# A trunk of convolution, gated linear attention and PEER experts: other buffers for U and V, other places for gathered rows, and an earlier hand-over in the first norm and the last sums

### Which function is being tuned?

```python
def _layer(x, conv_state, gla_state, ...):
    h = _rmsnorm(x, norm1_g)
    zc, zq, zk, zv, zr, za, zga, zgb = _split_cols(h @ w_in)
    a_out, conv_new = _conv_branch(zc, ...)      # glu, depthwise conv of 31 taps, layer norm, silu, projection
    o, gla_new = _gla_recurrence(q, k, v, lg, gla_state)
    ...
    merged = jax.nn.sigmoid(zga) * a_out + jax.nn.sigmoid(zgb) * b_out
    x = x + merged @ w_mix_out
    x = x + _peer(_rmsnorm(x, norm2_g), peer_wq, peer_k1, peer_k2, peer_u, peer_v)

def _peer(h, wq, k1, k2, u_tab, v_tab):
    ...                                          # 8 heads, the best 16 of 16384 experts for each token
    act = jax.nn.gelu(jnp.einsum('tkd,td->tk', u_tab[eb], hb))
    return jnp.einsum('tk,tkd->td', gb * act, v_tab[eb])
```

### What does the change do?

U and V loads take the buffer whose last load is the oldest, where they took load number modulo 3 or 4, and SyncE no longer waits for `gm_ready` ahead of load 259. The budget of rows goes from 4.1 to 3.65 for each block of V, from 13.0 to 16.0 in the first group's queries, and from 7.2 to 4.8 in the gap `r3` of the second group's heads. Two gaps of 2.4 are new in the second group's layer norm. In the first norm the last four k-tiles of squares are summed by TensorE with a matrix of ones, not reduced by VectorE first. The last sums wait for a half of a token tile, not for the whole.

```diff
@@ slots of the U and V loads
             lent = 2 * G_AT - 2 <= m < 2 * NB + 3
-            s = m % 3 if lent else m % 4
+            s = 3 if m == 2 * NB + 3 else min(range(3 if lent else 4), key=lambda i: last_in.get(i, i - 4))
             lay_in.append(last_in.get(s))
@@ tensor: norm1
-                for i in range(4):
+                for i in range(4 if g else 2):
                     pe.wait_ge(*sums_ready.at("ms1", g, i))
                     last = pe.matmul(bank[:, 0:N[g]], ones, x_sums[g][:, i, :], start=(i == 0), stop=(i == 3))
+                if g == 0:
+                    pe.wait_ge(*sq1_ready.at(0, 3))
+                    for k in range(12, 16):
+                        pe.matmul(bank[:, 0:PT], ones, sq1[0][:, k, :], start=False, stop=False)
+                    pe.wait_ge(*sums_ready.at("ms1", 0, 2))
+                    last = pe.matmul(bank[:, 0:PT], ones, x_sums[0][:, 2, :], start=False, stop=True)
@@ tensor: the last blocks of V
                     for half in range(2):
                         last = v_product(b, half, t)
-                ps_done.on(last, "tile", t)
+                        if b == NB - 1:
+                            ps_done.on(last, "tile", t, half)
@@ vector
             def x_row_sums(g):
-                for i in range(4):
+                for i in range(3 + g):
...
-                    spare((h, "r3"), 7.2)
+                    spare((h, "r3"), 4.8)
...
             def layer_norm(g):
                 n = N[g]
+                if g:
+                    spare(("ln", 0), 2.4)
                 dve.wait_ge(*sqln_ready.at(g))
...
                 dve.wait_ge(*tails_stored.at(g, HEADS - 1))
+                if g:
+                    spare(("ln", 1), 2.4)
                 merge_b(g, 0)
...
-                    spare((g, hd, "wq"), (13.0, 12.0)[g])
+                    spare((g, hd, "wq"), (16.0, 12.0)[g])
...
-                paced(work, 4.1)
+                paced(work, 3.65)
...
             for t in range(2):
-                dve.wait_ge(*ps_done.at("tile", t))
                 for q in range(4):
                     cols = slice(512 * q, 512 * q + 512)
+                    dve.wait_ge(*ps_done.at("tile", t, q // 2))
@@ scalar: layer_norm serves the new places
+                if g:
+                    serve(("ln", 0))
                 sqln_ready.on(fn(sq_ln[g], conv[g], ACT.Square), g)
...
+                if g:
+                    serve(("ln", 1))
@@ sync
                 if m == 2 * NB + 3:
                     sp.wait_ge(*ps_done.at("g", PT // 4 - 1))
-                    sp.wait_ge(*gm_ready.at(PT // 4 - 1))
                 uv_load(m)
```

### What does the profiler show before the change?

The page is one execution under the profiler, slowest core; times in us unless marked ns, Lnnn a source line. Parts: engine busy times, 40 slices in busy tenths (PEclk is TensorE's granted clock), DMA queues, the critical chain, the costliest instruction groups (busy, mean ns, idle before and its releaser), DMA issues.

```text
span 4699.0 us, 47163 instructions
## 1 busy us (share of the span) xinstructions
PE 4618.4 (98%) x18646; PEld 3349.0 (71%) x18646; DVE 2705.2 (58%) x4672; ACT 542.8 (12%) x1254; POOL 940.5 (20%) x691
## 2 busy tenths in 40 slices
PE   8999999999999999999999999999999999999999
PEld 7888888888757576667777778888888844434444
DVE  4433500027668697745555548885888855565551
ACT  1111200000111111010000111111322200000000
POOL 1000000000122323113443322222333322222220
PEclk9999999999999999999999999999999999999999
DMA  4434444545668779759998788889999999999994
GB/s 173 137 133 146 167 152 144 196 150 185 239 242 322 288 266 361 243 215 362 359 367 350 293 337 308 326 324 334 363 359 354 357 370 411 387 415 416 414 394 150
DMA packets 260176, 1352.19 MB, mean 288 GB/s; under 512 B 45666, under 2 KB 45922, under 8 KB 135667
## 3 DMA queue, kind: packets, MB, share of 16 engines
q1 hardware_dynamic: 166098, 665.98, 39.5%
q0 software_dynamic: 93856, 683.19, 36.8%
HBM read 1308.38 MB, written 40.16 MB: 287 GB/s over the span
## 4 chain that ended last, share of the span: by engine, by line
PE 89%; DMA 9%; DVE 2%; issue 0%; ACT 0%; SPq 0%; DVEq 0%; ACTq 0%
PE ps L373 39%; PE ps L670 17%; PE ps L689 7%; PE pm L689 7%; DMA RA<-in_peer_v 5%; PE ps L587 5%; PE ps L526 5%; DMA RA<-in_uT 2%; PE pm L430 1%; PE ps L595 1%; PE ps L534 1%; PE ps L681 1%; PE ps L481 1%; PE pm L474 1%; DVE CUR L890 1%; DMA out<-BIG 1%
## 5 line engine op out<-in xcount | busy, mean ns | idle before, releaser
L373 PE MATMUL ps<-X,BIG 128*128 128x320 f32 (+1 forms) x5632 | 1397.4, 410 | 0.5 <-ACT X L1719 0.5
L373 PEld LDWEIGHTS ps<-X,BIG 128*128 128x128 f32 x5632 | 1070.2, 191 | 311.6 <-issue 8.0
L670 PE MATMUL ps<-X,RA 128*128 128x256 f32 x4096 | 900.2, 380 | 8.2 <-DMA RA<-in_uT 7.8
L670 PEld LDWEIGHTS ps<-X,RA 128*128 128x128 f32 x4096 | 771.2, 190 | 117.9 <-DMA RA<-in_uT 15.1
L890 DVE SCALAR_TENSOR_TENSOR CUR<-RING,wexp,CUR 128x2048 f32<-128x2048 f32 x288 | 676.7, 2350 | 256.2 <-DMA RING<-in_peer_v,table 143.5
L884 DVE CUSTOM_DVE_ANT_0 RING<-RING,CUR 128x2048 f32<-128x2048 f32 x286 | 652.1, 2289 | 266.3 <-DMA RING<-in_peer_u,table 136.6
L1910 POOL DMA_INDIRECT RING<-in_peer_u,table x222 | 324.0, 1460 | 1046.5 <-DVE hidden L884 612.4
L1910 POOL DMA_INDIRECT RING<-in_peer_v,table x224 | 344.5, 1538 | 861.7 <-DVE CUR L890 701.0
L689 PE MATMUL ps<-RA,BIG 128*128 128x512 f32 x1024 | 487.6, 599 | 22.1 <-DMA RA<-in_peer_v 20.4
L689 PE MATMUL pm<-RA,BIG 128*128 128x512 f32 x1024 | 480.6, 592 | 1.3 <-DVE BIG L1385 1.3
L689 PEld LDWEIGHTS ps<-RA,BIG 128*128 128x128 f32 x1024 | 189.1, 190 | 286.1 <-issue 201.3
(11 more groups left out here) (298 smaller groups left out, 3160.2 us busy)
## 6 DMA issues: line engine op xcount, KB each, us to landing
BIG<-in_w_in_b SPq DMA_DIRECT2D x128, 1024.0 KB
RA<-in_uT SPq DMA_DIRECT2D x256, 512.0 KB
RA<-in_peer_v SPq DMA_DIRECT2D x256, 512.0 KB
BIG<-in_w_gb_b SPq DMA_DIRECT2D x32, 1024.0 KB
BIG<-in_w_ga_b SPq DMA_DIRECT2D x32, 1024.0 KB
BIG<-in_w_gla_o_b SPq DMA_DIRECT2D x32, 1024.0 KB
BIG<-in_w_mix_b SPq DMA_DIRECT2D x32, 1024.0 KB
BIG<-in_w_q_b SPq DMA_DIRECT2D x32, 1024.0 KB
```

Source lines behind the costliest of these rows:

```text
L373: last = pe.matmul(bank[:, 0:n], w(k, j * P, P), src[:, k, 0:n], start=(k == 0), stop=(k == kt - 1))
L670: last = pe.matmul(bank[:, 0:PT], half_slot[slot_of[m]][:, k % 8, :], h2T[1][:, k, 0:PT], start=(k == 0), stop=(k == KT - 1))
```

### What were the times without the change?

| | before |
|---|---|
| median of 3 runs | 4711.29 us (4703.56 to 4713.14) |
| the profiled execution | 4700.95 us, its span 4699.0 us |
| TensorE busy | 4618.4 us, 98% |
| VectorE busy | 2705.2 us, 58% |
| ScalarE busy | 542.8 us, 12% |
| DMA moved | 1352.19 MB, mean 288 GB/s |
| stage V | about 3774 us to 4689 us of the span |

### What happened to the run time?

About level: a run takes 0.44% less time than it did.

| | before | after |
|---|---|---|
| median | 4708.25 us (8 runs, 4703.16 to 4713.68) | 4691.46 us (8 runs, 4681.45 to 4698.15) |
| ratio to before | | 0.9956, 95% interval 0.9944 to 0.9968 |
| the profiled execution | 4700.95 us, span 4699.0 us | 4687.73 us, span 4685.6 us |
| TensorE busy | 4618.4 us | 4609.4 us |

The changed kernel is faster by 16.8 us in the medians, and by 15 to 26 us by the interval of the ratio.

A forecast was written before the change was run, and what follows sets the result against it. TensorE is busy 98% of the span, so only its 81 us of idle time could be won. V's buffers 3.25, first norm 1.5, end 1.24 and gap r3 1.3 sum to 7.3 us, so 4704 us, range 4693 to 4715.

The forecast's parts named there:

- the gap r3: Second group's heads: two rows instead of four free VectorE 4.8 us earlier; of 1.9 us key waits, 1.3 us is won.
- TensorE's 81 us of idle time: Whole kernel: TensorE is busy 98% of the span, so only its idle time, 81 us in all, can be won.
- The start of V: Entering V, load 260 goes to buffer 1, left 3.4 us earlier, not buffer 0; the first wait, 3.25 us, goes.
- The end: Last sums: two of the four run before TensorE stops, 1.24 us won.
- The first norm: First norm: one of four reductions leaves VectorE, 1.86 us; TensorE gets four short products; about 1.5 us net.
- The budgets that do nothing: First group's queries and V: 13.0 and 16.0 both give one pair; 3.65 leaves V's order of rows as it was.
- The rival that was named as strongest: V: six more rows bring seven further waits, 11 us; transfer alignment as much again, 4722 us; slower by over 0.2%: 0.09.

### Why was the prediction wrong, and where it was right?

**The main cause.** In the second group's heads, a sample state is stored to make room for the next but three, and TensorE needs that later one 10.45 us after the store is issued (1555.42 to 1565.87 us before, the latter being the start of its wait). Four gathered rows in the gap r3, just ahead, set four buffers free, and GpSimd issued four gathers of 1 MB in the ten us before the first store (from 1545.29 us). Beside them that store took 7.4 to 8.9 us and its reload 4.2 to 4.5 us, together more than 10.45 us. TensorE waited 1.2 to 2.7 us in each of the four heads, and in two of them its granted clock fell to 1.2 GHz around the wait; in the four traces with four rows in r3 it fell so around 10 of the 16 waits. The change lets two rows through, the store lands after 3.1 to 3.5 us, the reload is issued 4.2 us behind the store's issue, and both costs go. With this one number changed, 7.2 to 4.8, the kernel took 4691.5 us against 4710.8 us, 19.3 us less, as much as the whole change brought (16.8 us in the medians; interval 15 to 26 us).

**It is the gathers and not VectorE's time.** With idle work of 4.98 us put on VectorE in the place of the two rows, the kernel was still 19.8 us faster. With three rows in place of four it was 19.4 us faster: in the second head the reload was issued 6.2 us behind the store and landed 3.8 us later, 10.0 us in all, just in time. By the number of rows in r3, four, three or two, that first store took 7.4 to 9.0 us, 5.6 to 6.2 us, or 2.8 to 4.3 us. Number and nearness of the gathers changed together, so their shares are not told apart. The Trainium skill, page DMA: Bandwidth & Descriptors, section "Issuing engines are not separate DMA queues", states that DMAs started by any engine end up on the same 16 DMA engines and interleave. This case agrees: the same store of SyncE took 7.8 us with four gathers of GpSimd issued in the ten us before it, the last of them 2.4 us before, and 3.5 us with two, the last 6.6 us before.

**The step that failed: the gap r3 was priced at 1.3 us and is worth about 19 us.** The forecast saw that 7.2 lets four rows through and 4.8 only two, but asked only when VectorE comes free, and so counted only the 1.9 us for which TensorE waited for the keys. The line beside it, 7.4 us of waiting for the states, was left out, though the chain of waits of before has a store of 7.8 us and a reload of 4.5 us in that place. What an earlier or a fewer row makes GpSimd start was not asked.

**The second miss: idle time is not all that can be won.** The forecast took TensorE's 81 us of idle time as the bound, and gave no price to the clock. The four traces with four rows in r3 have 23.9, 44.4, 47.8 and 34.1 us at the lower clock in the second group's heads, a mean of 37.6 us; the four with three or two rows have 10.2, 3.4, 10.2 and 6.8 us, a mean of 7.7 us. Half of the difference, 14.9 us, is what products at half speed cost at most. The mean wait for states and keys in the heads, 7.9 and 1.9 us in the former, became 2.5 us of waits for VectorE in the latter, 7.3 us less. The sum, 22.2 us, stands beside the 21.4 us by which these heads became shorter (823.7 to 802.3 us in the mean). The Trainium skill, page TensorE: Matmul & The Clock Gate, section "HAM oscillation — how this bites in real kernels", tells of a kernel whose waits for DMA bring the clock down time and again, and counts half of the time at the lower level as the loss. This case agrees: behind a wait of 2.84 us four products took 3.67 us where they otherwise take 1.93 us. The clock's part was only taken from traces; no run changed the clock with the waits left as they were. It fell for a few us in traces without the waits too.

**The start of V: right in mechanism, 3.25 us forecast, 5.1 us in the traces.** The forecast was that load 260 no longer goes to the buffer used last. It had the other buffer left 3.4 us earlier; it was three products of 1.72 us, and load 260 was issued 10.6 us after V's first product before and 5.45 us after it in the changed kernel. With the new rule the first 26.7 us of V take 21.6 us, in all three traces that have it; the extra is the lower clock behind the old wait (in the trace of before the clock was at the lower level for 3.4 us there). Yet with the buffers changed alone the median moved by only 1.6 us, and the interval, 9 us faster to 6 us slower, cannot tell 5 us from nothing.

**The end: right.** 1.24 us forecast. From TensorE's last product to the end of the span it was 9.8 us and is 8.6 us.

**The first norm: 1.5 us forecast, 0.3 us between the two traces.** The projections began at 28.98 us and begin at 28.69 us; in the traces with the norm unchanged they begin between 28.23 and 30.03 us, so 0.3 us cannot be told from chance. The reduction that went was worth 1.86 us, but the four products that took its place occupy 3.62 us, and the last sum now waits behind them.

**The budgets that do nothing: right.** 13.0 and 16.0 in the queries, and 4.1 and 3.65 in V, give the same order of instructions on every engine, and with both changed alone the kernel took 4712.6 us against 4711.0 us (ratio 0.9976 to 1.0010). The rival that was named as strongest, longer waits in V for six more rows, did not come: V's waits for its rows went from 20.4 to 16.6 us. Its time was also added up wrongly: 11 us on top of the forecast, and as much again, give 4726 us and not 4722 us.

**What stays open.** The changed kernel with four rows in r3 took 4713.8 us against 4710.8 us, ratio 0.9991 to 1.0014. The start of V, the end and the first norm should have made it 6.6 us faster by their own stretches (5.1, 1.2 and 0.3 us), and the interval ends at 4 us. Its trace was 3.7 us longer than the one of before in V behind its first 26.7 us, with waits for transfers there and 10.2 us at the lower clock. Whether the other order of the buffers gives the gain of its start back later in V, or chance does, was not settled. U's second half took 554 to 560 us in seven traces and 549.5 us in the one of before, so U lost nothing that can be shown.

### What carries over to other kernels?

Before pricing work that is moved off a side engine, list what each piece sets free and which transfers start then; here two to four gathers of 1 MB in front of a store with a reload behind it made ten times the difference (19 us) of the waits that the engine's own time ended (1.9 us). Where a buffer has a deadline, compare the deadline (10.45 us here) with store plus reload: here 12.35 us made TensorE wait and 10.0 us did not, and the second row taken out showed no further gain (19.3 us with two rows out, 19.4 us with one). A short wait of TensorE is to be priced with the clock behind it, from a stretch of the same trace in which the clock fell.

### What did the runs show of the hardware that was not expected?

Waits of only 1.95 us and 2.84 us in the sample chunks, in which TensorE does small products with few rows or columns, were followed by 10 and 20 us at 1.2 GHz, as the product times of 3.67 us against 1.93 us show. The same wait in different executions cost very different amounts (the first head's, of 2.7 to 2.8 us, came with 3.4, 10.2, 20.5 and 20.5 us at the lower clock): the first head took 201.6, 204.9, 209.6 and 211.3 us with four rows in r3, and 197.4 to 199.1 us in the four traces without the wait. TensorE counts as busy in the slow stretches (5.00 us of 5.00 us), so neither its waits nor its idle time shows them; the granted clock does.
